# Layer norm statistics: sums and squares of ScalarE replaced by bn_stats and bn_aggr on VectorE, one tile after the other

## The edit

ScalarE's part of the layer norm is gone. For each half of a tile VectorE adds the residual and takes bn_stats of it, waiting for each to end before the next; bn_aggr turns both into mean and variance, a one-column addition gives var + eps, and the centring pass follows, in place in h instead of into nat. GpSimd only makes the power. Tile 1 starts when tile 0's scaling pass has been issued. In the fourth norm GpSimd makes the powers of layer norm and RMS norm tile by tile. The two clearing instructions of GpSimd, at the start and before the small loads, signal two semaphores in place of one, which the diff shows at one of its two places.

```diff
--- before.py
+++ after.py
@@ -233,7 +233,7 @@
 
         lam_in, lam_prod = tmp[:, 1, 0:256], tmp[:, 1, 256:320]
         lam_sum, lam_exp = piece(2), piece(3)
-        part_sum, neg_mean, var_eps, rstd = piece(4), piece(2), piece(2), piece(2)
+        stats, moments, var_eps, rstd = piece(24), piece(4), piece(2), piece(2)
         subln = piece(128)
         ms_in, ms_out = piece(24 * NT), piece(24 * NT)
         sq_sum = piece(24 * NT)
@@ -937,28 +937,6 @@
                     sc.wait_ge(sem(f"qk{b}_landed"), count.take(f"qk{b}_landed", 16))
                 sc.activation(qk_split[part][0][:, :], qkring[:, b, part * D:(part + 1) * D], ACT.Copy)\
                     .then_inc(sem("w_high"), 1)
-
-            def part_sums(t):
-                for k in range(2):
-                    sc.wait_ge(sem("norm_due"), count.take("norm_due"))
-                    at = slice(k * HALF, (k + 1) * HALF)
-                    sc.activation(tmp[:, t, at], h[:, t, at], ACT.Copy, accum_out=part_sum[:, 2 * t + k:2 * t + k + 1])\
-                        .then_inc(sem("part_summed"), 1)
-
-            def centred_squares(t):
-
-                sc.wait_ge(sem("mean_known"), count.take("mean_known"))
-                sc.wait_ge(sem("part_summed"), count.seen["part_summed"])
-                sc.activation(tmp[:, t, :], h[:, t, :], ACT.Square, bias=neg_mean[:, t:t + 1], accum_out=sq_sum[:, t:t + 1])\
-                    .then_inc(sem("squares_summed"), 1)
-
-            def layer_norm():
-                part_sums(0)
-                count.skip("part_summed", 2)
-                centred_squares(0)
-                part_sums(1)
-                count.skip("part_summed", 2)
-                centred_squares(1)
 
             def square_sum(t):
 
@@ -1044,7 +1022,6 @@
                 split_high(3, 1, "w1_used")
                 split_high(0, 0, "w0_used")
                 count.skip("acc_ready", 4)
-                layer_norm()
                 take_turned_high()
                 split_high(2, 1, "w1_used")
 
@@ -1243,15 +1219,12 @@
 
             def layer_norm():
                 for t in range(NT):
-                    po.wait_ge(sem("squares_summed"), count.take("squares_summed"))
-                    po.tensor_scalar(var_eps[:, t:t + 1], sq_sum[:, t:t + 1], 1.0 / D, LN_EPS, ALU.mult, ALU.add)\
-                        .then_inc(sem("mean_ready"), 1)
-                    power(rstd[:, t:t + 1], var_eps[:, t:t + 1], "mean_ready", "rstd_ready")
+                    power(rstd[:, t:t + 1], var_eps[:, t:t + 1], "var_ready", "rstd_ready")
 
             with count.loop(8, ms_ready=1):
                 power(ms_out[:, 0:2], ms_in[:, 0:2], "ms_ready", "rms_ready")
-            po.memset(pos_i[:, :], 0).then_inc(sem("pool_cleared"), 1)
-            po.wait_ge(sem("pool_cleared"), count.take("pool_cleared"))
+            po.memset(pos_i[:, :], 0).then_inc(sem("pos_cleared"), 1)
+            po.wait_ge(sem("pos_cleared"), count.take("pos_cleared"))
             pos = T["positions_2"]
             loads = [(pos_i[:, 0:2], bass.AP(pos.tensor, 0, [[1, P], [P, NT]])),
                      (pos_i[0:15, 2:3], bass.AP(pos.tensor, 31, [[16, N_CMP], [1, 1]])),
@@ -1287,9 +1260,9 @@
                     .then_inc(sem("mean_ready"), 1)
                 power(ms_out[:, t:t + 1], ms_in[:, t:t + 1], "mean_ready", "rms_ready")
 
-            layer_norm()
-            wide_rms(0)
-            wide_rms(1)
+            for t in range(NT):
+                power(rstd[:, t:t + 1], var_eps[:, t:t + 1], "var_ready", "rstd_ready")
+                wide_rms(t)
             po.wait_ge(sem("small_landed"), count.take("small_landed", 16 * N_SMALL))
             rms(24, 4)
             rms(0, 24)
@@ -1494,42 +1467,26 @@
 
                 if s == 0:
                     ve.wait_ge(sem("ln_landed"), count.take("ln_landed", 128))
-                def residual(t, k):
-                    ve.wait_ge(sem("acc_ready"), count.take("acc_ready"))
-                    part = h[:, t, k * HALF:(k + 1) * HALF]
-                    ve.scalar_tensor_tensor(out=part, in0=part, scalar=ALPHA, in1=ps[2 * t + k][:, :],
-                                            op0=ALU.mult, op1=ALU.add).then_inc(sem("norm_due"), 1)
-
-                def mean(t):
-                    ve.wait_ge(sem("part_summed"), count.take("part_summed", 2))
-                    then(ve.tensor_scalar(neg_mean[:, t:t + 1], part_sum[:, 2 * t:2 * t + 1],
-                                          part_sum[:, 2 * t + 1:2 * t + 2], -1.0 / D, ALU.add, ALU.mult))
-                    ve.sem_inc(sem("mean_known"), 1)
-
-                def centre(t):
-                    then(ve.scalar_tensor_tensor(out=nat[:, t, :], in0=h[:, t, :], scalar=neg_mean[:, t:t + 1],
-                                                 in1=ln_gb[:, s, 0, :], op0=ALU.add, op1=ALU.mult))
-
-                def scale(t):
+                for t in range(NT):
+                    for k in range(2):
+                        ve.wait_ge(sem("acc_ready"), count.take("acc_ready"))
+                        part = h[:, t, k * HALF:(k + 1) * HALF]
+                        then(ve.scalar_tensor_tensor(out=part, in0=part, scalar=ALPHA, in1=ps[2 * t + k][:, :],
+                                                     op0=ALU.mult, op1=ALU.add))
+                        then(ve.bn_stats(stats[:, 6 * k:6 * k + 6], part))
+                    then(ve.bn_aggr(moments[:, 2 * t:2 * t + 2], stats[:, 0:12].rearrange("p (k s) -> p k s", k=2)))
+                    ve.tensor_scalar(var_eps[:, t:t + 1], moments[:, 2 * t + 1:2 * t + 2], LN_EPS, None, ALU.add)\
+                        .then_inc(sem("var_ready"), 1)
+                    then(ve.scalar_tensor_tensor(out=h[:, t, :], in0=h[:, t, :], scalar=moments[:, 2 * t:2 * t + 1],
+                                                 in1=ln_gb[:, s, 0, :], op0=ALU.subtract, op1=ALU.mult))
                     ve.wait_ge(sem("rstd_ready"), count.take("rstd_ready"))
-                    last = ve.scalar_tensor_tensor(out=h[:, t, :], in0=nat[:, t, :], scalar=rstd[:, t:t + 1],
+                    last = ve.scalar_tensor_tensor(out=h[:, t, :], in0=h[:, t, :], scalar=rstd[:, t:t + 1],
                                                    in1=ln_gb[:, s, 1, :], op0=ALU.mult, op1=ALU.add)
                     if then_do:
                         then(last)
                         then_do(t)
                     else:
                         last.then_inc(sem("h_ready"), 1)
-
-                residual(0, 0)
-                residual(0, 1)
-                residual(1, 0)
-                mean(0)
-                residual(1, 1)
-                centre(0)
-                mean(1)
-                centre(1)
-                scale(0)
-                scale(1)
 
             def out_and_mlp(s, then_do=None):
 
```

More of the change, by code:

```diff
@@ L1219, in _ @@
             po.dma_start(subln, to_partitions(T["subln_a"][0])).then_inc(sem("subln_landed"), 16)
-            po.memset(neg_half, -0.5).then_inc(sem("pool_cleared"), 1)
-            po.wait_ge(sem("pool_cleared"), count.take("pool_cleared"))
+            po.memset(neg_half, -0.5).then_inc(sem("neg_half_set"), 1)
+            po.wait_ge(sem("neg_half_set"), count.take("neg_half_set"))
             po.wait_ge(sem("bias_rows_set"), count.take("bias_rows_set"))
```

## What the kernel has to compute

```python
def layer_norm(x, g, b):
    xf = x.astype(jnp.float32)
    mu = jnp.mean(xf, axis=-1, keepdims=True)
    var = jnp.mean(jnp.square(xf - mu), axis=-1, keepdims=True)
    y = (xf - mu) * lax.rsqrt(var + LN_EPS) * g.astype(jnp.float32) + b.astype(jnp.float32)
    return y.astype(x.dtype)
...
def first_block(x, w_in_a, lam_a, subln_a, w_out_a, w_kv_shared, w_q_b, w_out_b, rel_bias,
              ln1_g, ln1_b, ln2_g, ln2_b, w_up, w_down):
    ...
        h = layer_norm(DEEPNORM_ALPHA * h + mix, ln1_g[layer], ln1_b[layer])
        h = layer_norm(DEEPNORM_ALPHA * h + squared_relu_mlp(h, w_up[layer], w_down[layer]),
                       ln2_g[layer], ln2_b[layer])
    return h
```

## Baseline

| | |
|---|---|
| median of 3 runs | 1583.04 us (1582.86 to 1587.34) |
| the profiled execution's own time | 1582.86 us |
| span of the profiled execution | 1580.9 us |
| busy share PE, DVE, ACT, POOL | 85%, 62%, 34%, 22% |
| granted TensorE clock, mean of the span | 0.929 |
| granted clock, 156.9 to 168.6 us (first norm) | 0.74 |
| VectorE busy in the same 11.7 us | 8.64 us |
| ScalarE busy in the same 11.7 us | 6.31 us |
| starts of the four residual passes, second norm | 345.23, 346.62, 348.00, 349.39 us |
| end of the last scaling pass, fourth norm | 687.40 us |

### Its profile

The page is one execution under the profiler, slowest core; times in us unless marked ns, Lnnn a source line. Parts: engine busy times, 40 slices in busy tenths (PEclk is TensorE's granted clock), DMA queues, the critical chain, the costliest instruction groups (busy, mean ns, idle before and its releaser), DMA issues.

```text
span 1580.9 us, 19418 instructions
## 1 busy us (share of the span) xinstructions
PE 1348.2 (85%) x6366; PEld 955.1 (60%) x6366; DVE 984.1 (62%) x2326; ACT 544.2 (34%) x1118; POOL 349.8 (22%) x348
## 2 busy tenths in 40 slices
PE   6997899988988999977598667989788878788777
PEld 5896799977977999966377533434343434344323
DVE  4575655554556555565877467677776767677753
ACT  3443544453545444443254212222221222222221
POOL 0102000000001000012200155444443434444440
PEclk9997999998999999988789879989998999999998
DMA  9524455554315555433401199999999999999995
GB/s 343 210 77 95 162 183 188 183 208 138 109 51 180 195 182 188 159 117 116 160 1 54 44 418 420 421 420 421 421 421 421 421 422 421 421 421 421 421 421 230
DMA packets 97322, 407.36 MB, mean 258 GB/s; under 512 B 6875, under 2 KB 44444, under 8 KB 60412
## 3 DMA queue, kind: packets, MB, share of 16 engines
q0 software_dynamic: 39632, 277.12, 42.9%
q1 hardware_dynamic: 57644, 129.66, 24.0%
HBM read 405.42 MB, written 1.07 MB: 257 GB/s over the span
## 4 chain that ended last, share of the span: by engine, by line
PE 47%; DMA 23%; issue 13%; DVE 13%; ACT 2%; POOL 1%; DVEq 0%; SPq 0%; POOLq 0%; ACTq 0%
DMA arena_v<-in_peer_uv,prob 20%; PE ps L577 12%; PE ps L578 12%; PE ps L579 12%; PE ps L683 5%; DMA uv_mk<-in_peer_uv,prob 2%; DMA arena_u<-in_peer_uv,prob 1%; DVE w_low L1368 1%; PE ps L657 1%; PE ps L515 1%; PE ps L508 1%; DVE arena_v L1929 1%; DVE arena_u L1929 1%; DMA ring<-in_v_a 1%; PE ps L524 1%
## 5 line engine op out<-in xcount | busy, mean ns | idle before, releaser
L1368 DVE TENSOR_TENSOR w_low<-ring,w_high 128x1024 fp32r<-128x1024 f32 (+1 forms) x168 | 195.3, 1205 | 202.0 <-ACT w_high L922 201.7
L922 ACT ACTIVATE w_high<-ring 128x1024 fp32r<-128x1024 f32 (+1 forms) x168 | 166.1, 1038 | 243.0 <-PE ps L579 243.0
L683 PE MATMUL ps<-arena_u,sco 128*128 128x512 f32 x256 | 135.4, 655 | 66.7 <-ACT sco L1087 66.7
L577 PE MATMUL ps<-hT_high,w_high 128*128 128x256 f32 x512 | 145.1, 283 | 0.3
L578 PE MATMUL ps<-hT_low,w_high 128*128 128x256 f32 x512 | 144.8, 283 | 0.0
L579 PE MATMUL ps<-hT_high,w_low 128*128 128x256 f32 x512 | 144.6, 282 | 0.0
L1087 ACT ACTIVATE sco<-const,prob 128x128 f32<-128x128 f32 x256 | 83.8, 391 | 165.5 <-DVE prob L1939 152.6
L1098 ACT ACTIVATE prob<-prob 128x4 f32<-128x4 f32 (+1 forms) x65 | 13.4, 206 | 352.9 <-DVE prob L1929 352.9
L683 PEld LDWEIGHTS ps<-arena_u,sco 128*128 128x128 f32 x256 | 49.7, 203 | 129.5 <-ACT sco L1087 82.9
L683 PE MATMUL ps<-arena_v,sco 128*128 128x512 f32 x256 | 126.7, 619 | 0.0
L1247 POOL TENSOR_SCALAR small<-small 128x1 f32<-128x1 f32 x8 | 4.2, 529 | 531.8 <-ACT arena_v L952 531.8
(11 more groups left out here) (336 smaller groups left out, 2964.1 us busy)
## 6 DMA issues: line engine op xcount, KB each, us to landing
ring<-in_w_up SPq DMA_DIRECT2D x32, 1024.0 KB, 5.5
ring<-in_w_down SPq DMA_DIRECT2D x32, 1024.0 KB, 4.7
qkring<-in_qk_a SPq DMA_DIRECT2D x8, 1024.0 KB, 5.7
qkring<-in_qk_b SPq DMA_DIRECT2D x8, 1024.0 KB, 4.8
ring<-in_peer_wq SPq DMA_DIRECT2D x8, 1024.0 KB, 8.9
ring<-in_w_in SPq DMA_DIRECT2D x8, 860.0 KB, 4.4
ring<-in_v_a SPq DMA_DIRECT2D x4, 1024.0 KB, 12.9
ring<-in_w_out_a SPq DMA_DIRECT2D x4, 1024.0 KB, 9.5
```

What stands on the lines that cost most here:

```text
L577: pe.matmul(dst, a[0], b[0], start=start, stop=False, skip_group_check=True)
L683: last = pe.matmul(ps[2 * t + n][:, :], diag[:, k % N_DIAG, :], slots[k][:, D + n * HALF:D + (n + 1) * HALF], start=False, stop=(final and ...
L922: sc.activation(w_split[pair][0][:, part], ring[:, slot, part], ACT.Copy)\
L1368: ve.tensor_tensor(w_split[pair][1][:, part], ring[:, slot, part], w_split[pair][0][:, part].bitcast(F32), ALU.subtract)\
```

## On the chip

Slower: a run takes 0.74% more time than it did.

The changed kernel takes 1593.07 us (median of 8 runs, 1589.44 to 1601.8) against 1583.67 us before (8 runs, 1580.44 to 1589.46). The ratio is 1.0074, with a 95% interval of 1.0052 to 1.0095. How large the loss is depends on how it is taken: the two medians are 9.4 us apart, the ratio makes 11.7 us of 1583.67, with an interval of 8.2 to 15.0, and the median of all 29 executions of the changed kernel on record, 1594.53 us, lies 10.9 us above 1583.67. The profiled execution has a span of 1589.8 us and a granted clock of 0.926 (before: 1580.9 us and 0.929).

A forecast was written before the change was run, and what follows sets the result against it. The prediction took VectorE to bound the norms, with nothing else able to run around them. Losses of 3.0 + 1.7 + 3.0 + 0.7 = 8.4 us gave 1591 us, range 1586 to 1597.

The forecast's parts named there:

- a 512-wide bn_stats: On VectorE in each layer norm: put at the 0.7 us of a residual pass, four of them in a norm.
- bn_aggr and the small addition: On VectorE in each tile's statistics: put at 0.21 us each, with about 0.04 us between chained operations.
- the power on GpSimd: Between centring and scaling: a wait of 0.45 us, hidden in neither tile.
- the first and third norm: Two tiles of 6.35 us each on VectorE: 12.7 us, 3.0 more than 9.68, for each norm.
- The second: Norm behind the MLP: tile 0's statistics fit into waits for TensorE's sums, so it ends 1.7 us later.
- the fourth: Last layer norm: ScalarE freed early gives back some 1.0 us of the 1.7 lost; 0.7 stays.
- what follows the norms only moves later: Code behind the norms: shifted in time only, with nothing added to the 8.4 us.
- the rival: In the interleaving experiment: tile order is the cause; first norm near 9.7 us, kernel near 1585 us; no chance given.

## Review

### Why the prediction was right, and what it left out

The main cause of the loss (9.4 us between the medians, 11.7 by the ratio) is the statistics' own passes. ScalarE had made them beside VectorE; as bn_stats they stand in VectorE's queue, where TensorE waits for them. With bn_stats on 64 columns in place of 512, and all else as changed, its duration fell from 0.69 to 0.23 us, the four norms' sum from 53.82 to 47.28 us (45.67 before the change), and the kernel's median from 1593.07 to 1586.57 us, a ratio of 1.0010 (0.9990 to 1.0030) to the kernel before. As none of its ten runs took over 1589.39 us, the totals also hold scatter; the norms' rows do not.

In the first norm the account is this. Four bn_stats (2.78 us), two bn_aggr (0.42), two small additions (0.30) and 0.63 more of waiting for the power (1.08 for 0.45) came in. Two means (0.42) and 1.02 us of waiting for ScalarE went out. That makes 2.7 of the 2.86 us; the rest is gaps between instructions that wait for one another.

Point by point:

- The prediction put a 512-wide bn_stats at a residual pass, 0.7 us, and bn_aggr and the small addition at 0.21 each. They took 0.69, 0.21 and 0.15 us. Right.
- It said that the power on GpSimd would be waited for in each tile, 0.45 us each time. It was 0.52 to 0.55 us, eight times over. Right in kind and a little short. With the wait taken away, and a constant in its place, the norms' sum fell by 4.46 us.
- It sized the first and third norm at 12.7 us, 3.0 more than before. They took 12.54 and 12.49, 2.86 and 2.81 more. The second was to lose 1.7 and lost 1.57; the fourth was to lose 0.7 and lost 0.91. The sum of the four is 8.15 us against 8.4.
- It said that of the fourth norm's loss some is given back as ScalarE is free early. It is: before, the last sum of squares started 1.17 us after h was ready, behind a weight split; after, 0.1 us.
- One step did not hold: that what follows the norms only moves later. In the profiled executions the stretch from the first to the second norm grew by 1.79 us (180.46 - 178.67), that from the third to the fourth by 0.53. TensorE, idle twice in a norm in place of once, had a granted clock of 0.65 in the 6.3 us behind the first norm, where it had 0.96 before. The direction repeats: behind the first and third norm the clock was 0.95 to 0.98 in two profiles of the old norm and 0.65 to 0.91 in four profiles with one tile after the other. The size does not: in a second profile of the changed norms the clock behind the first was 0.91 and the stretch 178.96 us. Filler matmuls in the norms held the clock at 1.00 there and brought the stretch to 178.17 us, but behind the third norm it fell to 0.50 and the stretch grew to 181.01.
- That the forecast of 1591 us came so near is in part luck. In the pair of profiled executions the 2.3 us lost between the norms are nearly made up by 1.24 us less ahead of the first norm and 0.3 less behind the fourth, where the change has no part.
- The rest is spread over runs. Of 29 executions of the changed kernel ten took 1598.69 to 1602.89 us, above the top of the forecast range, and the others 1589.44 to 1596.24. The median of these nineteen is 1593.62, still 9.9 us above the kernel before, so the long ones do not make the result. Of the 38 executions of the kernel before that ran beside the experiments, one was above 1590 us (1594.79). No long execution of the changed kernel itself was profiled. In its variants TensorE ran at a granted clock near 0.50 for some 10 to 15 us longer, in code that is the same, either in the hybrid layer's attention (65.1 to 65.8 us from one power to the next, for 57.5) or ahead of the third norm. Why this happens more often than before is not settled. It is not tied to the norms alone: five variants had a clock of 0.93 to 0.97 from 10 to 60 us, ahead of any norm, where the kernel before and the profiled changed kernel had 1.00. Fillers in half of the wait ahead of the hybrid stage did not end it (1590.67 to 1599.88 us). With these fillers in both kernels the changed one took 1595.63 us and the one before 1583.48, 12.15 us apart; that difference holds the norms and the scatter together.

The order of the tiles was the rival. With the statistics of both tiles ahead of both centring passes, a norm behind attention took 11.53 us, where the changed kernel took 12.54 and the kernel before 9.68. So the order explains the waits for the power, 1.0 us of 2.86, and no more; and half of that was lost again, as transposes no longer start early. The kernel took 1597.8 us and was not faster.

Why the power is slow beside a centring pass and not beside a residual pass can be read from GpSimd's spans: 1.51 to 1.54 us beside the centring pass, which reads h and the gain from SBUF, and, with both tiles' statistics ahead of the centring passes, 0.58 us beside a residual pass, which reads one operand from SBUF and one from PSUM; and VectorE goes on about 0.5 us after the centring pass ends. In the first norm the power started 0.18 us behind the centring pass (159.03 and 158.85). The Trainium skill, page SBUF — State Buffer, section "SBUF: two separate sides", says that a VectorE instruction with two SBUF inputs and a GpSimd one that reads SBUF share a port pair under an exclusive lock, and that the later one fully blocks. The traces agree, with the numbers above.

On the clock, two profiled executions with the same norms and the same gaps of TensorE gave 0.65 and 0.91 in the 6.3 us behind the first norm, with 37 and 50 matmuls. The Trainium skill's page TensorE: Matmul & The Clock Gate (Part 1, section "What's actually happening") says that the number of slow matmuls at the start of one and the same kernel differs between runs. The traces agree in kind, behind a gap too. What decides between the two lengths of the hybrid stage, 57.5 and 65.1 us, no run here shows.

### What to carry to other kernels

Where one engine alone carries the critical stretch, moving another engine's work into its queue costs that work in full, even with an instruction made for it: one bn_stats is one pass (0.69 us for 512 columns). Set against it what goes out, here 1.4 us of means and waits for 3.5 us of new work in a norm. A one-column operation on GpSimd costs a wait when it is issued right ahead of a VectorE pass with two SBUF operands; put a pass with one SBUF operand beside it (0.58 us for 1.53 here). And when a stall of TensorE grows or is split in two, price the products behind it at the lower clock as well (0.3 to 1.8 us behind the first norm here), and expect runs to differ there. Two kernels are compared by the rows of several executions, not of one.

### What had not been expected of the hardware

- The interleaved order hid both powers and not one: the second took 1.53 us beside the centring passes and was still ready for its scaling pass, so VectorE's passes ran back to back (centring x2 in 2.60 us, scaling x2 in 2.48).
- With fillers in the gaps the clock was 1.00 through the first norm and behind it. In the third, with the same fillers and the same short waits behind them, it fell to 0.50 at 507 us and stayed there until 513.5, though TensorE was busy again from 507.55 us on.
- The same code of the hybrid layer had two lengths in the profiled executions, some 8 us apart (57.5 and 65.1 us), with a granted clock of 0.83 and then 1.00 in the one and 0.61 and then 0.50 in the other.
- The time at which the first norm starts, with nothing changed ahead of it, was 155.64 to 159.84 us in the profiled executions.
